# Row sums instead of tile sums, and two heads in one pass, in the attention of a one-core Trainium2 trunk layer

## The chip, the cores and the metric

The kernel is one launch on one core of a Trainium2 chip. The metric is the device time of that launch in microseconds, the median of the runs shown. The launch computes the layer for a prompt of 1,024 frames and, beside it, for eight running streams of 16 frames each (1,152 tokens in all). TensorE works on matmuls (PE; its weight loads are PEld), VectorE is DVE, ScalarE is ACT, GpSimd is POOL, and SP issues most DMAs.

## The reference

The change lies in the stick-breaking attention of the prompt, and in the last few lines of the layer:

```python
z = einsum('bthd,bshd->bhts', q, k) * SB_HEAD_DIM ** -0.5
mask = k_pos[None, :] < q_pos[:, None]
log_fail = where(mask, log_sigmoid(-z), 0.0)
after = cumsum(log_fail, axis=3, reverse=True) - log_fail      # sum over the later keys
a = where(mask, exp(log_sigmoid(z) + after), 0.0)
o = einsum('bhts,bshd->bthd', a, v)
...
y = x + rms_norm(merged @ w_out, g_post)
```

With softplus(z) = -log_sigmoid(-z), the logarithm of a weight is z minus the sum of softplus over this key and all later ones. There are 8 heads of 64, and all inputs and outputs are fp32.

## The kernel before

The eight heads are worked on as four pairs (`PAIRS`). For each pair the program runs an attention stage and then a recurrence stage (HGRN2); behind the four pairs come the gates, the branch products and the output product. Every engine has its own hand-written queue, and the engines meet only at semaphores; nothing reorders a queue, so a wait holds up all that stands behind it on its engine.

**The attention stage** has 24 steps, listed in `STEPS` as (wd, j, h): two windows of 512 queries (wd), the 128-key tiles j of a window from the latest to the first (4 tiles, then 8), and for each tile the two heads h of the pair. Tile rank `q` counts tiles already done for this head and window. On the diagonal only the columns from `first_col` on (384, 256, 128, 0) are worked on. The loop has 27 rounds (`B_STEPS`), since a step's parts are spread over several rounds n:

- PE, round n: the score product of step n into PSUM bank `Z[n % 3]` (L685, L686), half of the round's pieces of the next projection (L623; `B_PIECES` says how many pieces of 8 matmuls each round gets, 36 in all), then for step n - 2 the products that subtract the sums (L699): triangular `negtri` times the high and low halves `SPH`, `SPL` of the softplus tile, and an all -1 matrix times the sum `SUM` over the later tiles, as two halves `SUH`, `SUL`. After the other pieces comes the value product of step n - 3 (L739), in plain fp32: its weights are the values of both heads (128 columns), its output is 128 rows, of which only one head's 64 are used. So each head has an accumulator bank of its own (`OH`: banks 5 and 7).
- ACT, round n: E = exp(scores) (L1116), log(1 + E) (L1118), then the weights of step n - 2, exp of the finished bank (L1126), then the projection windows that ended (`window_recurrence`, `forget`).
- DVE, round n: softplus made safe (L1370), the diagonal's mask (L1374), high and low halves (L1381, L1383), for q > 1 the halves of the running sum (L1389, L1391). In places it also gates the window's output (L1401, two instructions of 64 partitions), copies the streams' inputs (round 12, L1415 to L1418), scans the decays (rounds 15 to 23, L1423), turns windows (L1254) and splits the next weights (L1244, L1246).
- POOL: masks the diagonal of the weights (L1678) and keeps the running sum of softplus tiles (`later_sum`, L1660 to L1670).

fp32r products ("rounded" halves) pass the array once; plain fp32 products show as two records.

**The end.** For each of three token windows, DVE scales and adds the residual for rows 0 to 2 and 3 to 5 (L1614, L1619), and POOL does rows 6 and 7 (`finish`, L1724, L1726); SP stores each group when it is done.

Of the kernel before, what the change touches and what calls it, by code (L numbers as in the profile page):

```python
# [165 lines left out]

def output_product(n):
# [15 lines left out]
def sum_rows_until(n):  # L183

    return sum(tile_rank(i) > 1 for i in range(n + 1))


SPLITS, SUM_SPLITS = rows_until(NS - 1), sum_rows_until(NS - 1)
# [12 lines left out]
def build(nc, xT, wch, ckT, cv, st, c1, c2, yT, okT, ov, osp, oss, spill):  # L201
    with ExitStack() as ctx:
# [69 lines left out]
        negones_r, _ = take("negones_r", [P, P], F32R)  # L272
# [6 lines left out]
        E = [take(f"E{i}", [P, QW])[0] for i in range(3)]  # L279
        SPH = [take(f"SPH{i}", [P, QW], F32R)[0] for i in range(2)]  # L280
        SPL = [take(f"SPL{i}", [P, QW], F32R)[0] for i in range(2)]
        SUM = [take(f"SUM{h}", [P, QW])[0] for h in range(2)]
        SUH = [take(f"SUH{h}", [P, QW], F32R)[0] for h in range(2)]
        SUL = [take(f"SUL{h}", [P, QW], F32R)[0] for h in range(2)]
        aw_o = off[0]
        Aw = [take(f"Aw{i}", [P, QW])[0] for i in range(2)]
# [50 lines left out]
        OH = (OB, XB)  # L337
# [45 lines left out]
        s_S = sem("later_sum")  # L383
        s_sph = sem("softplus_high")
        s_spl = sem("softplus_low")
        s_Sh = sem("later_sum_high")
        s_Sl = sem("later_sum_low")
# [81 lines left out]
        s_yg3 = sem("y_scaled_gpsimd")  # L469
        s_yo3 = sem("y_done_gpsimd")  # L470
# [18 lines left out]
        def attention_over(eng, p):  # L489

            need(eng, s_a, NS * (p + 1))
            need(eng, s_S, SUMS * (p + 1))
# [15 lines left out]
        def _(sp):  # L508
# [77 lines left out]
            for w in range(NW):  # L586
                for lo, hi in ((0, 3), (3, 6), (6, 8)):
# [15 lines left out]
        def _(pe):  # L603
# [64 lines left out]
            for p in range(PAIRS):  # L668
# [5 lines left out]
                for n in range(B_STEPS):  # L674
                    if n < NS:
# [5 lines left out]
                        need(pe, s_a, t - 2)  # L681

                        c0 = min(c0, QW // 2)
                        keys, queries = slice(j * P, (j + 1) * P), slice(wd * QW + c0, (wd + 1) * QW)
                        nc.tensor.matmul(Z[n % 3][:, c0:QW], KS[h][:, keys], QS[h][:, queries], start=True, stop=False)  # L685
                        nc.tensor.matmul(Z[n % 3][:, c0:QW], KS[h][:, keys], QL[h][:, queries],  # L686
# [4 lines left out]
                    if 2 <= n <= NS + 1:  # L691
# [6 lines left out]
                        def add(weights, rows, lo):  # L698
                            return nc.tensor.matmul(Z[m % 3][:, lo:QW], weights, rows[:, lo:QW], start=False, stop=True,  # L699
                                                    skip_group_check=True)  # L700

                        if q == 0:
                            pe.wait_ge(s_cr, 2)
                            pe.wait_ge(s_sp, t + 1)
                            i = add(negtri, E[m % 3], c0)
# [17 lines left out]
                    if n >= 3:  # L723
                        m = n - 3
                        wd, j, h = STEPS[m]
                        c0, t = first_col(m), NS * p + m
                        if m == 0:
                            need(pe, s_oc, 3 * p)
                            pe.wait_ge(s_te, 6 * p + 3)
                        if m == 1:  # L730
                            need(pe, s_kn, NT * p)
                            need(pe, s_knl, NT * p)
                            need(pe, s_hl, 3 * p)
                        if j == 4 * wd + 3:
                            need(pe, s_gA, 2 * p + wd)
                        pe.wait_ge(s_a, t + 1)
                        if diagonal(m):
                            pe.wait_ge(s_am, DIAGS * p + diagonals_until(m))
                        nc.tensor.matmul(OH[h][:, c0:QW], v_nat[:, j * P:(j + 1) * P], Aw[m % 2][:, c0:QW],  # L739
                                         start=(j == 4 * wd + 3), stop=(j == 0), skip_group_check=True).then_inc(s_av, 1)  # L740
# [198 lines left out]
        def _(act):  # L939
# [166 lines left out]
            for p in range(PAIRS):  # L1106
# [3 lines left out]
                for n in range(B_STEPS):  # L1110
                    if n < NS:
                        c0, t = first_col(n), NS * p + n
                        act.wait_ge(s_qk, t + 1)
                        need(act, s_cum, t - 2)
                        need(act, s_S, SUMS * p + (sums_until(n - 3) if n >= 3 else 0))
                        nc.scalar.activation(E[n % 3][:, c0:QW], Z[n % 3][:, c0:QW], ACT.Exp).then_inc(s_E, 1)  # L1116
                        act.wait_ge(s_E, t + 1)
                        nc.scalar.activation(E[n % 3][:, c0:QW], E[n % 3][:, c0:QW], ACT.Ln, bias=1.0).then_inc(s_L, 1)  # L1118
                    if 2 <= n <= NS + 1:
# [6 lines left out]
                        nc.scalar.activation(Aw[m % 2][:, c0:QW], Z[m % 3][:, c0:QW], ACT.Exp).then_inc(s_a, 1)  # L1126
# [110 lines left out]
        def _(dve):  # L1237
# [59 lines left out]

            def values_low(p, c):
# [34 lines left out]
            V.tensor_copy(negones_r[:, :], negones).then_inc(s_cr, 1)  # L1333
# [26 lines left out]
            for p in range(PAIRS):  # L1360

                recurrence_over(dve, p - 1, norm=False)
                late = []
                for n in range(B_STEPS):
                    if n < NS:

                        c0, t = first_col(n), NS * p + n
                        h, q, e = STEPS[n][2], tile_rank(n), E[n % 3]
                        dve.wait_ge(s_L, t + 1)
                        i = V.scalar_tensor_tensor(e[:, c0:QW], e[:, c0:QW], 88.0, Z[n % 3][:, c0:QW], ALU.min, ALU.max)  # L1370
# [14 lines left out]
                        if q > 1:  # L1385

                            cs = first_col(n - 2)
                            dve.wait_ge(s_S, SUMS * p + sums_until(n - 2))
                            V.tensor_copy(SUH[h][:, cs:QW], SUM[h][:, cs:QW]).then_inc(s_Sh, 1)  # L1389
                            dve.wait_ge(s_Sh, SUM_SPLITS * p + sum_rows_until(n))  # L1390
                            V.tensor_tensor(SUL[h][:, cs:QW], SUM[h][:, cs:QW], SUH[h][:, cs:QW].bitcast(F32),  # L1391
                                            ALU.subtract).then_inc(s_Sl, 1)
# [60 lines left out]
                for m in range(A_STEPS):  # L1453
                    if m == 0:

                        dve.wait_ge(s_Ls, 3 * p + 1)
                        dve.wait_ge(s_cr, 3)
# [150 lines left out]
            for w in range(NW):  # L1608

                y, x = yb[:, 0:6, w * WIN:(w + 1) * WIN], xres[:, 0:6, w * WIN:(w + 1) * WIN]  # L1610
                dve.wait_ge(s_yr, w + 1)
                dve.wait_ge(s_ev, OUT_W0 + 20 + 2 * w)
                for lo, hi in ((0, 3), (3, 6)):
                    V.tensor_tensor(y[:, lo:hi, :], y[:, lo:hi, :], yrs[w][:, None, :].broadcast_to([P, hi - lo, WIN]),  # L1614
                                    ALU.mult).then_inc(s_yg, 1)
                    dve.wait_ge(s_yg, 2 * w + (1 if lo == 0 else 2))
# [6 lines left out]
        def _(pool):  # L1623
# [26 lines left out]
            for p in range(PAIRS):  # L1650

                def later_sum(n):

                    h, q = STEPS[n][2], tile_rank(n)
                    c0, t = first_col(n), NS * p + n
                    src, dst = E[n % 3], SUM[h]
                    pool.wait_ge(s_sp, t + 1)
                    if q == 0:
                        need(pool, s_Sl, SUM_SPLITS * p + sum_rows_until(n))
                        G.tensor_copy(dst[:, c0:QW], src[:, c0:QW]).then_inc(s_S, 1)  # L1660
                        return
                    if q == 1:
                        pool.wait_ge(s_cum, t + 1)
                    else:
                        pool.wait_ge(s_Sl, SUM_SPLITS * p + sum_rows_until(n))
                    pool.wait_ge(s_S, SUMS * p + sums_until(n - 2))
                    lo = first_col(n - 2)
                    if lo > c0:
                        G.tensor_copy(dst[:, c0:lo], src[:, c0:lo])
                    G.tensor_tensor(dst[:, lo:QW], dst[:, lo:QW], src[:, lo:QW], ALU.add).then_inc(s_S, 1)  # L1670

                recurrence_over(pool, p - 1, norm=False)
                for n in range(B_STEPS):
                    if 2 <= n <= NS + 1 and diagonal(n - 2):
# [3 lines left out]
                        G.tensor_tensor(Aw[m % 2][:, c0:c0 + P], Aw[m % 2][:, c0:c0 + P], causal, ALU.mult).then_inc(s_am, 1)  # L1678
                    if 1 <= n <= NS and tile_rank(n - 1) == 1:
                        later_sum(n - 1)  # L1680
                    if n < NS and STEPS[n][1] > 0 and tile_rank(n) != 1:
                        later_sum(n)
# [37 lines left out]
            def finish(w):  # L1720
# [117 lines left out]
```

## Time and profile before

| | |
|---|---|
| median of 3 runs | 1159.7 us (1159.08 to 1160.31) |
| the profiled execution | 1159.81 us |
| its span, first to last instruction | 1158.0 us |
| mean granted TensorE clock | 0.991 |
| busy: PE, PEld, DVE, ACT, POOL | 1109.8, 1039.7, 739.9, 466.6, 278.6 us |

A span is the time from the first to the last instruction; 1.8 us lie around it. Busy time of PE includes the pipeline's tail of each matmul, so a busy PE is not a PE at its peak. The rows further down come from four views: windows (busy time in stretches), the chain of waits (what released what, back from the end), groups of instructions by line and shape, and the timeline.

### The profile page before, as it was taken

What the parts mean: (1) busy time and instruction counts of PE and PEld (TensorE: products, weight loads), DVE (VectorE), ACT (ScalarE), POOL (GpSimd) and SP (SyncE); (2) the same over time, 40 slices, a digit from 0 to 9 for tenths busy, and PEclk for the clock granted to TensorE, in tenths of its full rate; (3) what the DMA queues carried; (4) which work ended last, traced back from release to release, by engine and by line L of the source; (5) the groups of instructions that cost most, each with busy time, mean ns of one, the idle gap of its engine ahead of it and who ended that gap; (6) DMA issues with size and microseconds to landing.
All of it is one profiled execution on the core that took longest, in us unless ns stands there. A gap on an engine that the chain in (4) does not pass through costs nothing.

```text
span 1158.0 us, 17212 instructions
## 1 busy us (share of the span) xinstructions
PE 1109.8 (96%) x6486; PEld 1039.7 (90%) x6486; DVE 739.9 (64%) x1347; ACT 466.6 (40%) x923; POOL 278.6 (24%) x306
## 2 busy tenths in 40 slices
PE   3999999999999999999999999999999999999994
PEld 2899988999988999988999987999999999999993
DVE  7747986787986787986787995764332312352228
ACT  4345544155544155543146545346022232242221
POOL 2113422213422213422114422110211100121225
PEclk9999999999999999999999999999999999999997
DMA  6023021115021115021115021205111111111144
GB/s 241 19 71 117 19 91 55 39 46 164 19 92 55 40 39 171 20 91 55 39 40 171 19 91 55 101 19 179 56 37 37 54 39 37 43 49 37 38 182 163
DMA packets 41458, 84.89 MB, mean 73 GB/s; under 512 B 2080, under 2 KB 22176, under 8 KB 41248
## 3 DMA queue, kind: packets, MB, share of 16 engines
q1 hardware_dynamic: 40800, 81.43, 21.6%
q10 hardware_dynamic: 576, 2.36, 0.6%
q8 instruction: 52, 0.85, 0.3%
q14 instruction: 30, 0.25, 0.1%
HBM read 67.27 MB, written 16.52 MB: 72 GB/s over the span
## 4 chain that ended last, share of the span: by engine, by line
PE 88%; DVE 6%; ACT 2%; DMA 1%; issue 1%; SPq 0%; DVEq 0%; ACTq 0%
PE bank L623 56%; PE bank L909 9%; PE bank L699 5%; PE bank L739 5%; PE bank L832 2%; PE bank L855 2%; PE bank L686 2%; PE bank L685 2%; DVE xw L1344 1%; DVE imaskL L1303 1%; DVE yb L1614 1%; PE bank L873 1%; PE bank L783 1%; PE bank L761 1%; DVE St L1530 1%
## 5 line engine op out<-in xcount | busy, mean ns | idle before, releaser
L623 PE MATMUL bank<-xl,wh 128*128 128x384 f32 x1344 | 459.0, 342 | 6.7 <-DVE xl L1340 6.7
L623 PE MATMUL bank<-xh,wh 128*128 128x384 f32 x1344 | 454.9, 338 | 4.3 <-ACT xh L1090 3.5
L623 PE MATMUL bank<-xh,wl 128*128 128x384 f32 x1344 | 456.7, 340 | 0.0
L623 PEld LDWEIGHTS bank<-xl,wh 128*128 128x128 f32 x1344 | 253.5, 189 | 14.3 <-DVE xl L1340 8.1
L623 PEld LDWEIGHTS bank<-xh,wh 128*128 128x128 f32 x1344 | 253.8, 189 | 13.5 <-issue 10.6
L623 PEld LDWEIGHTS bank<-xh,wl 128*128 128x128 f32 x1344 | 253.9, 189 | 7.9 <-issue 4.2
L1244 DVE CAST wh<-wr 128x1024 fp32r<-128x1024 f32 x64 | 51.1, 798 | 102.3 <-PE bank L623 102.3
L1034 ACT ACTIVATE slot<-bank,ngate 128x384 f32<-128x384 f32 x48 | 27.7, 578 | 190.7 <-PE bank L623 188.0
L1701 POOL TENSOR_TENSOR imaskH<-i_nat,k 128x512 fp32r<-128x512 f32 (+1 forms) x36 | 50.5, 1407 | 188.1 <-PE bank L832 188.1
L1246 DVE TENSOR_TENSOR wl<-wr,wh 128x1024 fp32r<-128x1024 f32 x64 | 93.1, 1454 | 2.2
L1713 POOL TENSOR_TENSOR slot<-slot,slot 128x384 f32<-128x384 f32 x24 | 32.7, 1364 | 241.0 <-DVE slot L1579 240.8
L1116 ACT ACTIVATE E<-bank 128x512 f32<-128x512 f32 (+3 forms) x96 | 46.9, 489 | 96.6 <-PE bank L686 96.4
L739 PE MATMUL bank<-Aw,v_nat 128*128 128x512 f32 (+3 forms) x192 | 77.4, 484 | 0.0
L1578 DVE TENSOR_TENSOR slot<-bank,slot 128x384 f32<-128x384 f32 x24 | 13.4, 557 | 100.2 <-PE bank L909 100.2
L1670 POOL TENSOR_TENSOR SUM<-SUM,E 128x512 f32<-128x512 f32 (+3 forms) x64 | 60.2, 941 | 60.5 <-DVE SUL L1391 43.8
L1370 DVE SCALAR_TENSOR_TENSOR E<-E,bank 128x512 f32<-128x512 f32 (+3 forms) x96 | 52.6, 548 | 33.9 <-ACT E L1118 33.8
L909 PE MATMUL bank<-gl,wh 128*128 128x384 f32 x192 | 65.0, 339 | 0.0
L909 PE MATMUL bank<-gh,wh 128*128 128x384 f32 x192 | 65.0, 339 | 0.0
L909 PE MATMUL bank<-gh,wl 128*128 128x384 f32 x192 | 65.0, 339 | 0.0
L1126 ACT ACTIVATE Aw<-bank 128x512 f32<-128x512 f32 (+3 forms) x96 | 46.2, 481 | 42.3 <-PE bank L699 42.3
L1530 DVE SCALAR_TENSOR_TENSOR St<-St,gg,bank 128x128 f32<-128x128 f32 x128 | 44.3, 346 | 23.6 <-PE bank L855 15.8
L1303 DVE SCALAR_TENSOR_TENSOR imaskL<-i_nat,k,imaskH 128x128 fp32r<-128x128 f32 x160 | 53.5, 397 | 0.0
(193 smaller groups left out, 1749.1 us busy)
## 6 DMA issues: line engine op xcount, KB each, us to landing
wr<-wch SPq DMA_DIRECT2D x64, 512.0 KB, 3.7
KTc<-ckT SPq DMA_DIRECT2D x4, 2048.0 KB, 8.9
Vc<-cv SPq DMA_DIRECT2D x4, 2048.0 KB, 8.3
xw<-xT SPq DMA_DIRECT2D x6, 768.0 KB, 10.1
graw<-gated SPq DMA_DIRECT2D x8, 576.0 KB, 5.8
xres<-xT SPq DMA_DIRECT2D x1, 4608.0 KB, 16.6
yT<-yb SPq DMA_DIRECT2D x6, 576.0 KB, 3.0
okT<-kT ACTq DMA_DIRECT2D x4, 576.0 KB, 3.0
```

The source lines that it names most:

```text
L623: i = nc.tensor.matmul(CH[n % 2][:, 0:WIN], weights[:, k, :], rows[:, k, w * WIN:(w + 1) * WIN], start=(m == 0), stop=(m == 23))
L699: return nc.tensor.matmul(Z[m % 3][:, lo:QW], weights, rows[:, lo:QW], start=False, stop=True, skip_group_check=True)
L739: nc.tensor.matmul(OH[h][:, c0:QW], v_nat[:, j * P:(j + 1) * P], Aw[m % 2][:, c0:QW], start=(j == 4 * wd + 3), stop=(j == 0), skip_group_c ...
L909: i = nc.tensor.matmul(bk[:, 0:WIN], weights[:, t, :], rows[:, ROW_OF[t], w * WIN:(w + 1) * WIN], start=(m == 0), stop=(m == 11))
L1116: nc.scalar.activation(E[n % 3][:, c0:QW], Z[n % 3][:, c0:QW], ACT.Exp).then_inc(s_E, 1)
L1244: V.tensor_copy(wh[g % 2][:, :, :], wr[g % 3][:, :, :]).then_inc(s_whi, 1)
L1246: V.tensor_tensor(wl[g % 3][:, :, :], wr[g % 3][:, :, :], wh[g % 2][:, :, :].bitcast(F32), ALU.subtract).then_inc(s_wlo, 1)
L1303: i = V.scalar_tensor_tensor(imaskL[:, b0 + b, :], i_nat[:, c * P:(c + 1) * P], rows[:, b:b + 1], imaskH[:, b0 + b, :].bitcast(F32), ALU.m ...
L1370: i = V.scalar_tensor_tensor(e[:, c0:QW], e[:, c0:QW], 88.0, Z[n % 3][:, c0:QW], ALU.min, ALU.max)
L1530: V.scalar_tensor_tensor(St[(n + 1) % 8][:, :], St[n % 8][:, :], gg[:, n:n + 1], Z[b % 2][:, s * P:(s + 1) * P], ALU.mult, ALU.add).then_i ...
L1670: G.tensor_tensor(dst[:, lo:QW], dst[:, lo:QW], src[:, lo:QW], ALU.add).then_inc(s_S, 1)
L1701: G.tensor_tensor(imaskH[:, b0:b0 + blocks, :], i_nat[:, None, c * P:(c + 1) * P].broadcast_to([P, blocks, P]), rows[:, :, None].broadcast ...
```

## The change

- The running sum is no longer kept as a tile. Row 0 of a finished bank holds score minus the sum over all keys of this and the later tiles. ACT copies row 0 of the raw scores (`zr`) while it makes E, and when the weights are made DVE takes the difference of the two rows, which is minus the sum, and writes its high half to row 0 and its low half to row 32 of a zeroed tile `RT` (`later_row`: three instructions on one partition, 20 of the 24 steps). One product with `rows_r`, whose rows 0 and 32 are ones, takes the place of two with -1. POOL's `later_sum` goes, and so do `SUH`, `SUL` on DVE.
- The value product is made for both heads in every second round: two products with 64 weight columns each, one into rows 0 to 63 and one into rows 64 to 127 of the one bank `OB`. The gating is then one instruction.
- Bank 7 becomes a fourth score bank (`ZB`); E has two buffers and not three, Aw three and not two; waits change with them.
- At the end of the program DVE does all three row groups; POOL's `finish` goes.

```diff
+def row_col(n):
+    return min(first_col(n), QW // 2)
...
-        OH = (OB, XB)
+        ZB = (*Z, XB)
...
@@ SP, stores of y @@
-                    if lo < 6:
-                        sp.wait_ge(s_yo, 2 * w + lo // 3 + 1)
-                    else:
-                        sp.wait_ge(s_yo3, w + 1)
+                    sp.wait_ge(s_yo, 3 * w + i + 1)
...
@@ PE, round n @@
-                        need(pe, s_a, t - 2)
+                        need(pe, s_a, t - 3)
+                        if n >= 4:
+                            need(pe, s_S, SUMS * p + sums_until(n - 4))
...
                             add(negtri_r[:, :], SPH[m % 2], c0)
-                            cs = first_col(m - 2)
-                            if q == 1:
-                                pe.wait_ge(s_S, SUMS * p + sums_until(m - 2))
-                                add(negones, SUM[h], cs)
-                            else:
-                                pe.wait_ge(s_Sh, SUM_SPLITS * p + sum_rows_until(m))
-                                add(negones_r[:, :], SUH[h], cs)
-                                pe.wait_ge(s_Sl, SUM_SPLITS * p + sum_rows_until(m))
-                                add(negones_r[:, :], SUL[h], cs)
+                            pe.wait_ge(s_Sl, SUMS * p + sums_until(m - 2))
+                            add(rows_r[:, :], RT[h], row_col(m - 2))
                             pe.wait_ge(s_spl, SPLITS * p + rows_until(m))
                             i = add(negtri_r[:, :], SPL[m % 2], c0)
...
-                    if n >= 3:
+                    if n >= 4 and n % 2 == 0:
...
-                        nc.tensor.matmul(OH[h][:, c0:QW], v_nat[:, j * P:(j + 1) * P], Aw[m % 2][:, c0:QW],
-                                         start=(j == 4 * wd + 3), stop=(j == 0), skip_group_check=True).then_inc(s_av, 1)
+                        for h in range(2):
+                            r = slice(DH * h, DH * h + DH)
+                            nc.tensor.matmul(OB[r, c0:QW], v_nat[:, j * P + DH * h:j * P + DH * h + DH],
+                                             Aw[(n - 4 + h) % 3][:, c0:QW], start=(j == 4 * wd + 3), stop=(j == 0),
+                                             skip_group_check=True).then_inc(s_av, 1)
...
@@ ACT, round n @@
-                        need(act, s_cum, t - 2)
-                        need(act, s_S, SUMS * p + (sums_until(n - 3) if n >= 3 else 0))
+                        if n >= 2 and tile_rank(n - 2) == 0:
+                            act.wait_ge(s_cum, t - 1)
+                        elif n >= 2:
+                            act.wait_ge(s_spl, SPLITS * p + rows_until(n - 2))
...
+                        if STEPS[n][1] > 0:
+                            need(act, s_Sl, SUMS * p + (sums_until(n - 4) if n >= 4 else 0))
+                            nc.scalar.activation(zr[n % 4][0:1, row_col(n):QW], ZB[n % 4][0:1, row_col(n):QW], ACT.Copy)
...
-                        need(act, s_av, t - 1)
+                        need(act, s_av, t - 2)
...
@@ DVE @@
+            def later_row(p, m):
+
+                h, cols = STEPS[m][2], slice(row_col(m), QW)
+                row = zr[m % 4][0:1, cols]
+                dve.wait_ge(s_a, NS * p + m + 1)
+                V.tensor_tensor(row, ZB[m % 4][0:1, cols], row, ALU.subtract).then_inc(s_S, 1)
+                dve.wait_ge(s_S, SUMS * p + sums_until(m))
+                dve.wait_ge(s_rz, 2 * (p + 1))
+                V.tensor_copy(RT[h][0:1, cols], row).then_inc(s_Sh, 1)
+                dve.wait_ge(s_Sh, SUMS * p + sums_until(m))
+                V.tensor_tensor(RT[h][32:33, cols], row, RT[h][0:1, cols].bitcast(F32), ALU.subtract).then_inc(s_Sl, 1)
...
+                for h in range(2):
+                    V.memset(RT[h][:, :].bitcast(F32), 0.0).then_inc(s_rz, 1)
...
+                    if 2 <= n <= NS + 1 and STEPS[n - 2][1] > 0:
+                        later_row(p, n - 2)
...
-                            for g in range(2):
-                                r = slice(DH * g, DH * g + DH)
-                                i = V.tensor_tensor(zA[r, wd * QW:(wd + 1) * QW], OH[g][r, :], zA[r, wd * QW:(wd + 1) * QW],
-                                                    ALU.mult)
-                            i.then_inc(s_gA, 1)
+                            z = zA[:, wd * QW:(wd + 1) * QW]
+                            V.tensor_tensor(z, OB[:, :], z, ALU.mult).then_inc(s_gA, 1)
...
@@ DVE, end of the program; Y_ROWS = ((0, 3), (3, 6), (6, 8)) @@
-                for lo, hi in ((0, 3), (3, 6)):
+                for i, (lo, hi) in enumerate(Y_ROWS):
```

On POOL, `later_sum` with its calls and `finish` with its calls are taken out; the masks (L1678) and the sums of squares (L1718) stay. In the prologue `rows_r` is made by three memsets where `negones_r` was one copy.

## Rows read from the trace of the kernel before

**Rows 1.** Busy time by engine, the four attention stages added up, and their mean
```profile
sum 367.00, PE 367.00 PEld 326.54 DVE 297.01 ACT 198.78 POOL 126.12; mean PE 91.75 PEld 81.64 DVE 74.25 ACT 49.70 POOL 31.53
```

**Rows 2.** Chain of waits, first attention stage: shares by line; start, us, what
```profile
by line: PE bank L623 55.1%; PE bank L699 17.0%; PE bank L739 16.7%; PE bank L686 4.8%; PE bank L685 4.7%; PE bank L633 1.1%; PE bank L761 0.6%; PE bank L756 0.5%
...
83.83 0.12 PE bank L685
...
162.13 0.94 PE bank L699 x4
163.06 1.39 PE bank L623 x8
...
174.47 0.86 PE bank L739 x2
```

**Rows 3.** Chain of waits, start of the first recurrence stage
```profile
175.78 1.85 PE bank L761 x16
177.63 8.53 PE bank L623 x48
```

**Rows 4.** Timeline of VectorE, first attention stage: start us, us, instruction, idle before
```profile
88.33 0.69 DVE L1244 CAST wh<-wr 128x1024 fp32r<-128x1024 f32 x1
...
113.86 0.42 DVE L1370 SCALAR_TENSOR_TENSOR E<-E,bank 128x256 f32<-128x256 f32 x1 [2.82 <-ACT E L1118]
...
117.43 0.29 DVE L1374 TENSOR_TENSOR E<-E,k 128x128 f32<-128x128 f32 x1
...
122.27 0.64 DVE L1416 COPY kTs<-kT 128x128 f32<-128x128 f32 x1
...
123.25 0.21 DVE L1418 COPY zAs<-zA 128x128 f32<-128x128 f32 x1
...
164.63 0.68 DVE L1370 SCALAR_TENSOR_TENSOR E<-E,bank 128x512 f32<-128x512 f32 x1
165.34 0.43 DVE L1381 CAST SPH<-E 128x512 fp32r<-128x512 f32 x1
165.80 0.69 DVE L1383 TENSOR_TENSOR SPL<-E,SPH 128x512 fp32r<-128x512 f32 x1
166.41 0.42 DVE L1389 CAST SUH<-SUM 128x512 fp32r<-128x512 f32 x1
```

**Rows 5.** VectorE groups by line and shape: busy us, mean ns, idle before
```profile
L1370 DVE SCALAR_TENSOR_TENSOR E<-E,bank 128x512 f32<-128x512 f32 x48 | 32.5, 678 | 5.4 <-ACT E L1118 5.4
...
L1391 DVE TENSOR_TENSOR SUL<-SUM,SUH 128x512 fp32r<-128x512 f32 x32 | 22.2, 693 | 1.1
...
L1423 DVE TENSOR_TENSOR_SCAN lf<-k,lf 128x128 f32<-128x128 f32 x36 | 15.1, 418 | 0.0
L1389 DVE CAST SUH<-SUM 128x512 fp32r<-128x512 f32 x32 | 13.4, 420 | 0.0
...
L1401 DVE TENSOR_TENSOR zA<-bank,zA 64x512 f32<-64x512 f32 x16 | 11.0, 689 | 21.3 <-PE bank L739 20.8
...
L1391 DVE TENSOR_TENSOR SUL<-SUM,SUH 128x256 fp32r<-128x256 f32 x16 | 6.8, 426 | 0.6
L1370 DVE SCALAR_TENSOR_TENSOR E<-E,bank 128x256 f32<-128x256 f32 x16 | 6.7, 422 | 14.7 <-ACT E L1118 14.5
...
L1254 DVE COPY i_nat<-bank 128x384 f32<-128x384 f32 x12 | 6.4, 532 | 0.0
...
L1389 DVE CAST SUH<-SUM 128x256 fp32r<-128x256 f32 x16 | 4.6, 286 | 0.0
```

**Rows 6.** Timeline of VectorE at the end of the program
```profile
1136.55 1.36 DVE L1614 TENSOR_TENSOR yb<-yb,yrs 128x1152 f32<-128x1152 f32 x1 [1.09 <-ACT yrs L1220]
...
1140.74 2.95 DVE L1614 TENSOR_TENSOR yb<-yb,yrs 128x1152 f32<-128x1152 f32 x1
...
1152.14 1.36 DVE L1619 TENSOR_TENSOR yb<-yb,xres 128x1152 f32<-128x1152 f32 x1
```

**Rows 7.** Timeline of GpSimd at the same place
```profile
1145.43 2.79 POOL L1726 TENSOR_TENSOR yb<-yb,xres 128x768 f32<-128x768 f32 x1
```

More of the change, by code:

```diff
@@ L180, in rows_until @@
     return sum(tile_rank(i) > 0 for i in range(n + 1))
-def sum_rows_until(n):
-    return sum(tile_rank(i) > 1 for i in range(n + 1))
-SPLITS, SUM_SPLITS = rows_until(NS - 1), sum_rows_until(NS - 1)
+SPLITS = rows_until(NS - 1)
+def row_col(n):
+    return min(first_col(n), QW // 2)
 SW = PAST + P
@@ L271, in build @@
         negtri_r, _ = take("negtri_r", [P, P], F32R)
-        negones_r, _ = take("negones_r", [P, P], F32R)
+        rows_r, _ = take("rows_r", [P, P], F32R)
         bm, _ = take("bm", [P, NBLK + STREAMS])
@@ L277, in build @@
         bt_o = off[0]
-        E = [take(f"E{i}", [P, QW])[0] for i in range(3)]
+        E = [take(f"E{i}", [P, QW])[0] for i in range(2)]
         SPH = [take(f"SPH{i}", [P, QW], F32R)[0] for i in range(2)]
         SPL = [take(f"SPL{i}", [P, QW], F32R)[0] for i in range(2)]
[L282 to L286, printed above, removed]
+        RT = [take(f"RT{h}", [P, QW], F32R)[0] for h in range(2)]
+        zr = [take(f"zr{i}", [P, QW])[0] for i in range(4)]
+        aw_o = off[0] + 4 * QW
+        Aw = [take(f"Aw{i}", [P, QW])[0] for i in range(3)]
         hrs_s, _ = take("hrs_s", [P, P])
@@ L491, in attention_over @@
             need(eng, s_a, NS * (p + 1))
-            need(eng, s_S, SUMS * (p + 1))
+            need(eng, s_Sl, SUMS * (p + 1))
         def recurrence_over(eng, p, norm=True):
@@ L680, in _ @@
                             pe.wait_ge(s_qkl, 6 * (p + 1))
[L681 to L683 removed]
+                        if n == 3:
+                            need(pe, s_kn, NT * p)
+                            need(pe, s_knl, NT * p)
+                            need(pe, s_hl, 3 * p)
+                        need(pe, s_a, t - 3)
+                        if n >= 4:
+                            need(pe, s_S, SUMS * p + sums_until(n - 4))
+                        c0 = row_col(n)
                         keys, queries = slice(j * P, (j + 1) * P), slice(wd * QW + c0, (wd + 1) * QW)
[L685 to L686 removed]
+                        nc.tensor.matmul(ZB[n % 4][:, c0:QW], KS[h][:, keys], QS[h][:, queries], start=True, stop=False)
+                        nc.tensor.matmul(ZB[n % 4][:, c0:QW], KS[h][:, keys], QL[h][:, queries],
                                          start=False, stop=True).then_inc(s_qk, 1)
@@ L698, in add @@
                         def add(weights, rows, lo):
-                            return nc.tensor.matmul(Z[m % 3][:, lo:QW], weights, rows[:, lo:QW], start=False, stop=True,
+                            return nc.tensor.matmul(ZB[m % 4][:, lo:QW], weights, rows[:, lo:QW], start=False, stop=True,
                                                     skip_group_check=True)
                         if q == 0:
-                            pe.wait_ge(s_cr, 2)
+                            pe.wait_ge(s_cr, 3)
                             pe.wait_ge(s_sp, t + 1)
-                            i = add(negtri, E[m % 3], c0)
+                            i = add(negtri, E[m % 2], c0)
                         else:
@@ L1332, in _ @@
             V.tensor_copy(negtri_r[:, :], negtri).then_inc(s_cr, 1)
-            V.tensor_copy(negones_r[:, :], negones).then_inc(s_cr, 1)
+            V.memset(rows_r[:, :].bitcast(F32), 0.0).then_inc(s_cr, 1)
+            dve.wait_ge(s_cr, 2)
+            for r in (0, 32):
+                i = V.memset(rows_r[r:r + 1, :].bitcast(F32), 1.0)
+            i.then_inc(s_cr, 1)
             dve.wait_ge(s_mt, 1)
@@ L1677, in _ @@
                         pool.wait_ge(s_a, NS * p + m + 1)
[L1678 to L1682, printed above, removed]
+                        G.tensor_tensor(Aw[m % 3][:, c0:c0 + P], Aw[m % 3][:, c0:c0 + P], causal, ALU.mult).then_inc(s_am, 1)
                     for w12 in ended(B_PIECES[n]):
@@ L1730, in _ @@
                     add_square(k, w)
-            pool.wait_ge(s_xr, 16)
-            add_square(KT_N - 2, 0)
-            add_square(KT_N - 2, 1)
-            finish(0)
-            add_square(KT_N - 2, 2)
-            finish(1)
-            finish(2)
+            for w in range(NW):
+                add_square(KT_N - 2, w)
 def constants():
```

77 lines of the change are left out of this document (20 added, 57 removed).

## The prediction

> **What bounds the kernel now.** I read the windows view first, over the four attention stages, since nearly all of the change lies there: in 367.00 us PE is busy 367.00 us, DVE 297.01 (mean 74.25 of 91.75 a stage), ACT 49.70, POOL 31.53 [rows 1]. TensorE never pauses there. The chain of waits of the first stage agrees: each piece of it is a PE line; the sums (L699) hold 17.0% and the value products (L739) 16.7% of its 93 us [rows 2]. So removed PE work is worth its full length, until another queue needs longer than PE. The next fullest queue is DVE, and the change gives DVE more to do. The timeline of DVE then tells how its instructions follow each other, and the groups by shape what each costs. The last views are the end of the program on DVE and POOL.
>
> **PE work removed.** Value products: 16.7% of 93 us are 15.5 us a stage, 0.86 us at 512 columns [rows 2]. Two 64-column halves that overlap fully take half, 7.75 us less. The nearest row that shows strips side by side is the streams' score product: 8 products of 512 columns in four 32-column strips take 1.85 us [rows 3], where eight of 0.86 us one by one would take 6.9. Two rounds of 0.86 are 1.72; so 0.13 us goes on entering, and the 48 records behind take 8.53 us, where 8 take 1.39 [rows 2, 3], so 0.19 on leaving: 0.32 us a visit, 12 visits a stage, 3.8 us. Net -3.9 us a stage. Bounds: -7.75 (overlap, no cost of entering) and +3.8 (no overlap); I take the middle, since the row is of the same kind, fp32 in column strips.
>
> The Trainium skill (TensorE: Matmul & The Clock Gate, Packing small matmuls) says that matmuls start and end strictly in program order. By that rule the second half's first pass would wait for the first half's second one, and a pair would take three passes and not two: PE would need 3.9 us more a stage, and rival (a) below would end at 1145 us. The trace disagrees: sixteen records in 1.85 us leave no room for that order [rows 3].
>
> Sums: four products at 512 take 0.94 us [rows 2], so 0.235 each. One goes in 16 of 24 steps (eight at 512, four at 384, four at 256 columns, like 13 at 512): -3.05 us. For q = 1 two short passes become one; between 0 and one product's 0.235, counted as nothing. PE alone would then need 91.75 - 3.9 - 3.05 = 84.8 us a stage.
>
> **DVE work added.** A row of sums is three instructions on one partition. No row shows a one-partition operation. From above, the same columns on more partitions: the gating, which reads a bank too, takes 689 ns on 64 partitions, against 693 ns for a 128-partition subtraction, both 512 columns [rows 5]. So the number of partitions did not matter and columns do (426 ns at 256). From below, the shortest full row, a 128x128 copy of 0.21 us [rows 4]. I take the upper end, since 64 and 128 partitions cost the same.
>
> How instructions follow each other [rows 4]: one that needs the one before starts 0.03 us behind its end (164.63 + 0.68, then 165.34), an independent one 0.08 us ahead of it (165.80 + 0.69, then 166.41). With these, in us for 512, 384 (halfway) and 256 columns [rows 5]: softplus 0.71, 0.58, 0.45; high half 0.45, 0.38, 0.32; low half 0.61, 0.48, 0.35; a row of sums (subtract 0.72, copy 0.45, subtract 0.61) 1.78, 1.44, 1.12. A mask is 0.32 [rows 4].
>
> **The DVE queue from round 10 on.** Rounds 10 and 11: 0.45 + 0.32 + 0.32 + 0.35 + row 1.12 = 2.56 each. 12 and 13: 1.76 + 1.12 = 2.88. 14 and 15: 2.09 + 1.44 = 3.53. Rounds 16 to 23: 1.77 + 1.78 = 3.55 each, 28.4. Beside them nine scans of 0.34, three turns of 0.45, two weight splits of 1.86 (a cast of 0.69 [rows 4] and a subtraction of 1,024 columns, 8/9 of 1.36 [rows 6]), one gating of 0.61 where there were two, and the copies of round 12. These lasted 1.9 us; one took 0.64 us for a shape that took 0.21 a microsecond later [rows 4], while POOL was adding tiles. Without those adds I count 1.2. Sum: 5.1 + 5.8 + 7.1 + 28.4 + 3.1 + 1.35 + 3.7 + 0.6 + 1.2 = 56.3 us.
>
> Round 10's softplus started at 113.86 [rows 4], 30.0 us into the stage. PE is about 0.9 us ahead by then, but E of round 10 must now wait for the product of round 8's sums, half a round later; I take 29.6. From there DVE has no pause: ahead of each row of sums it has the next step's softplus and halves to do, 1.4 to 2.1 us, and ACT makes the weights that the row waits for in that time (0.6 us at most for 512 columns). The last row of sums (round 23) is thus ready at 29.6 + 56.3 - 0.3 (the scan behind it) = 85.6 us. Behind it PE has two sum products (0.47), two pieces of 1.39 and the last value pair (0.86 + 0.32): 90.1 us. POOL keeps its masks; I add 0.3 for collisions: **90.4 us** against 91.5 from the first score product (83.83) to the end of the last value product (174.47 + 0.86) [rows 2], 1.1 less a stage, 4.4 in all. PE would be through at 84.8; the rest of its gain becomes a wait for rows of sums.
>
> **Edits that I cost at nothing.** ACT's copies of score rows (20 a stage, at most an exponential of 512 columns) lie in a queue that is busy 49.70 of 91.75 us [rows 1]; they delay softplus, which waits in DVE's line anyway; with DVE free they would cost 0.5 us a round in latency that two rounds of lead cover. E's earlier reuse in rounds 2, 3, 10 and 11 holds up ACT's logarithm and the previous step's weights behind it by half a round; counted in round 10's start. PE's new wait ahead of the scores is for the first instruction of the same row of sums that the round's L699 needs; pieces and value products queue behind it. Clearing RT (twice per pair) fits where DVE waits for the first scores; without that cover about 0.6 us a pair. The prologue's memsets replace a copy. POOL's adds hide nothing. SP stores the same bytes in the same order.
>
> **The end.** DVE's scaling of 1,152 columns takes 1.36 us alone and 2.95 us while POOL works on its rows [rows 6, 7]. With DVE alone a window is 1.39 + 1.28 twice and, for 768 columns at two thirds, 0.96 + 0.85: 7.15 us. From 1136.55 two windows end at 1150.85, against 1152.14 + 1.36 = 1153.50 [rows 6]: -2.6 us. The last store shrinks, counted as nothing.
>
> **Sum.** The profiled execution took 1159.81 us, 0.1 above the median. 1159.8 - 4.4 - 2.6 = 1152.8, I say **1153 us**.
>
> **Rivals.**
> (a) Rows of sums are cheap and PE stays the bound. At the low end three instructions of 0.2 us are 0.6 and not up to 1.78; already at half price DVE is done ahead of PE. Then 4 x 6.7 and 2.6 us go: 1130 us. For it: nothing but the lower bound. 9%.
> (b) Slower: each row of sums costs DVE more than a tile would, since each of its instructions waits for the one before and the first for ACT. Rounds 10 to 23 hold 14 rows, 42 instructions: 0.1 us more on each is 4.2 us a stage, 16.8 in all: 1170 us. It decides from 0.04 us an instruction on (7.0 / 168). Against it: the same chain of cast and subtraction shows 0.03 us [rows 4], which is counted. 16%.
> (c) The halves do not overlap: PE needs 91.75 - 3.05 + 3.8 = 92.5 us and bounds again: 4 x 0.75 - 2.6, 1160 us, no change. Against it [rows 3]. 8%.
> (d) The end gets longer: DVE's instructions keep the mean of alone and beside POOL, 2.15 us, and carry POOL's rows too: two windows of 8.6 + 2.9 end 6 us later, not 2.6 earlier: 1161 us. 5%. The Trainium skill (Perfetto Trace Analysis, Optimizing Scalar/DVE Operations) advises the opposite of this edit, to offload a saturated DVE, if need be to GpSimd, but adds that this may not help as the two share a port. By the advice alone the end would lengthen; the rows side with the caveat [rows 6, 7].
>
> **Chances.** The forecast holds 62%, with a range of its own of 1145 to 1160 (10% on the rows' price is 2.5 us a stage, less below, where PE takes over). About 0.2% (2.3 us) is what can be told from no change. Faster by more: 0.53 of the 0.62, all of (a), half of (c), a little of (d): 0.67. Same: 0.08 + 0.04 + 0.04 + 0.01 = 0.17. Slower: 0.16, nearly all (b). The range leaves out (a) and the upper half of (b): 1141 to 1165.
>
> **What would show it.** Stages of about 90 us with DVE busy over 90% and PE pausing some 5 us at L699, longest near the last rounds; a one-partition subtraction of 512 columns near 0.69 us; both halves' records starting within a few ns of each other; DVE at the end at 1.36 us throughout. PE without pauses and 85 us a stage would prove (a); subtractions near 0.8 us, (b); value records one behind the other, (c).

## The result, and the profile after

The changed kernel takes 1170.12 us (median; 1167.48 to 1173.03) beside 1159.39 us for the kernel before: **0.95% slower**, ratio 1.0095 with a 95% interval of 1.0068 to 1.0122. The forecast was 1153 us with a range up to 1165, so sign and range were both missed. The profiled execution took 1173.03 us, its span is 1171.1 us against 1158.0 before: 13.1 us to explain.

The windows view shows where they are: one row for each attention stage, from the first score product to the end of the last value product (columns as in [rows 1], then the mean granted clock of TensorE).

```profile
83.71:179.34 95.63, 88.96 (x463) 72.70 (x462) 82.68 (x174) 53.83 (x125) 11.89 (x19) 0.98 0.22 73
262.38:356.88 94.50, 87.79 (x465) 71.53 (x463) 85.04 (x179) 55.05 (x129) 13.00 (x20) 1.00 0.26 86
439.93:536.30 96.37, 89.42 (x465) 73.03 (x463) 85.37 (x179) 55.04 (x129) 12.59 (x20) 0.98 0.27 85
619.36:716.94 97.58, 90.63 (x465) 74.01 (x463) 85.37 (x179) 55.05 (x129) 12.59 (x20) 0.97 0.26 84
sum 384.08, PE 356.81 PEld 291.27 DVE 338.46 ACT 218.98 POOL 50.07; mean PE 89.20 PEld 72.82 DVE 84.61 ACT 54.74 POOL 12.52
```

The four stages sum to 384.1 us where they took 367.0 [rows 1]; the same limits on the trace of before give 366.8, so +17.3. DVE is up from 74.25 to 84.61 us a stage, PE has pauses for the first time, and in three stages the clock is below 1.00. From the end of the fourth stage to the end of the span 4.2 us are gained: 17.3 - 4.2 = 13.1.

The chain of waits of the first stage, all TensorE before [rows 2], now runs through DVE, and the waits of TensorE name the two ends of a row of sums (line waited for; us over the whole launch, times, longest):

```profile
by line: PE bank L621 22.0%; issue 15.9%; DVE E L1388 8.3%; DVE zr L1303 7.9%; DVE SPH L1399 5.6%; DVE RT L1308 5.5%; PE bank L703 5.5%; DVE RT L1306 5.3%; PE bank L733 3.4%; DVE E L1392 3.2%; PE bank L689 2.6%; PE bank L756 1.9%; DVE lf L1
```
```profile
PE bank L703 <- DVE RT L1308: 12.7, 12, 2.7
PE bank L689 <- DVE zr L1303: 11.9, 20, 0.9
```

The groups of DVE by shape, the rows that answer to [rows 5]:

```profile
L1308 DVE TENSOR_TENSOR RT<-zr,RT 1x512 fp32r<-1x512 f32 x32 | 22.4, 700 | 1.1
L1303 DVE TENSOR_TENSOR zr<-bank,zr 1x512 f32<-1x512 f32 x32 | 21.5, 672 | 0.0
...
L1306 DVE CAST RT<-zr 1x512 fp32r<-1x512 f32 x32 | 13.3, 415 | 1.1
```

One partition costs what 128 do: 700, 672 and 415 ns. That price was right. What was not is how instructions follow each other, and how long they last beside GpSimd. The timeline of DVE in the first stage, from the softplus of round 10 to the last row of sums, with two of GpSimd's instructions there:

```profile
114.89 0.42 DVE L1388 SCALAR_TENSOR_TENSOR E<-E,bank 128x256 f32<-128x256 f32 x1 [0.82 <-ACT E L1118]
...
138.91 0.83 DVE L1308 TENSOR_TENSOR RT<-zr,RT 1x512 fp32r<-1x512 f32 x1
...
166.16 0.68 DVE L1308 TENSOR_TENSOR RT<-zr,RT 1x512 fp32r<-1x512 f32 x1
166.88 0.42 DVE L1432 TENSOR_TENSOR_SCAN lf<-k,lf 128x128 f32<-128x128 f32 x1
...
170.24 1.38 DVE L1401 TENSOR_TENSOR SPL<-E,SPH 128x512 fp32r<-128x512 f32 x1
171.54 0.67 DVE L1303 TENSOR_TENSOR zr<-bank,zr 1x512 f32<-1x512 f32 x1
...
172.70 0.68 DVE L1308 TENSOR_TENSOR RT<-zr,RT 1x512 fp32r<-1x512 f32 x1
```
```profile
138.70 0.49 POOL L1667 TENSOR_TENSOR Aw<-Aw,k 128x128 f32<-128x128 f32 x1 [3.88 <-ACT Aw L1126]
...
170.08 1.00 POOL L1639 TENSOR_TENSOR zB<-zB,tmpT 128x384 f32<-128x384 f32 x1 [6.40 <-ACT tmpT L959]
```

The scan needs nothing of L1308, yet it starts 0.04 us behind its end (166.84), not 0.08 ahead as an independent instruction did before [rows 4]. The SPL subtraction takes 1.38 us beside GpSimd, 0.69 alone, and the low half of a row 0.83 us beside a mask (L1667), 0.68 alone. All of this delays the last row: from the softplus of round 10 on, 31.2 us into the stage, DVE never pauses for as much as 0.1 us, and the last row is ready at 89.7 us. So DVE's queue is what TensorE waits for, as its timeline shows:

```profile
170.26 0.51 PE L703 MATMUL bank<-SPH,negtri_r 128*128 128x512 f32 x1 [0.17 <-DVE SPH L1399]
173.43 0.79 PE L703 MATMUL bank<-RT,rows_r 128*128 128x512 f32 x1 [2.67 <-DVE RT L1308]
...
175.09 0.52 PE L621 MATMUL bank<-xl,wh 128*128 128x384 f32 x1
...
177.12 0.34 PE L621 MATMUL bank<-xh,wh 128*128 128x384 f32 x1
...
178.26 1.08 PE L733 MATMUL bank<-Aw,v_nat 128*64 128x512 f32 x4
```
```profile
169.00:173.00 4.00, 1.59 (x6) 0.39 (x5) 3.86 (x7) 0.97 (x3) 1.00 (x1) 1.00 0.44 169
173.00:175.00 2.00, 1.57 (x4) 1.37 (x5) 1.90 (x7) 0.31 (x1) 0.00 (x0) 0.50 0.00 0
175.00:177.00 2.00, 2.00 (x9) 2.00 (x9) 1.08 (x4) 0.29 (x1) 0.00 (x0) 0.64 0.00 0
```

TensorE waits 2.67 us for RT, and behind that pause the granted clock (the windows' PEclk, third number from the end) is 0.50, 1.2 GHz: a piece's matmul takes 0.52 us where it takes 0.34 a little later. The value products overlap as forecast: four records, two passes of each half, take 1.08 us from the first start to the last end, where the two records of one product of the kernel before take 1.02 (174.31 to 175.33).

At the end DVE takes 1.36 us throughout and nothing beside GpSimd:

```profile
1153.77 1.36 DVE L1623 TENSOR_TENSOR yb<-yb,yrs 128x1152 f32<-128x1152 f32 x1 [2.39 <-ACT yrs L1220]
...
1167.28 0.96 DVE L1628 TENSOR_TENSOR yb<-yb,xres 128x768 f32<-128x768 f32 x1
```

Two windows take 1168.24 - 1153.77 = 14.5 us (forecast 14.3; before 16.95, [rows 6]). The span ends 2.9 us after DVE, before 4.5 us after it: behind DVE's last instruction SP now stores one group of two rows, where it had one of three and one of two to store.

### The profile page after: what moved, and what is told of

It is laid out like the page before. It is cut to its first block, busy times and chain, and to the rows that moved or that the text cites. A ratio compares the mean times of both kernels' runs of the same rounds, so it can differ in the third digit from the quotient of the medians.

```text
span 1171.1 us, 17168 instructions
## 1 busy us (share of the span) xinstructions
PE 1100.5 (94%) x6406; PEld 1005.7 (86%) x6406; DVE 775.2 (66%) x1467; ACT 487.2 (42%) x1003; POOL 185.8 (16%) x180
## 4 chain that ended last, share of the span: by engine, by line
PE 68%; DVE 20%; issue 7%; ACT 4%; DMA 1%; SPq 0%; DVEq 0%; ACTq 0%
PE bank L621 45%; PE bank L904 9%; DVE E L1388 3%; DVE zr L1303 3%; PE bank L827 2%; DVE SPH L1399 2%; DVE RT L1308 2%; PE bank L850 2%; DVE RT L1306 2%; PE bank L703 2%; PE bank L733 1%; DVE E L1392 1%; DVE xw L1360 1%; DVE imaskL L1315 1%; PE bank L689 1%
## 5 line engine op out<-in xcount | busy, mean ns | idle before, releaser
L1244 DVE CAST wh<-wr 128x1024 fp32r<-128x1024 f32 x64 | 43.5, 680 | 102.3 <-PE bank L621 102.3
L1667 POOL TENSOR_TENSOR Aw<-Aw,k 128x128 f32<-128x128 f32 x64 | 34.8, 544 | 172.4 <-ACT Aw L1126 172.4
L1401 DVE TENSOR_TENSOR SPL<-E,SPH 128x512 fp32r<-128x512 f32 (+2 forms) x80 | 53.2, 665 | 2.8
L689 PEld LDWEIGHTS bank<-QS,KS 128*128 128x128 f32 x96 | 17.9, 187 | 41.4 <-issue 31.3
```

The costliest lines, as they stand in the source:

```text
L1244: V.tensor_copy(wh[g % 2][:, :, :], wr[g % 3][:, :, :]).then_inc(s_whi, 1)
L1401: V.tensor_tensor(SPL[n % 2][:, c0:QW], e[:, c0:QW], SPH[n % 2][:, c0:QW].bitcast(F32), ALU.subtract).then_inc(s_spl, 1)
L1667: G.tensor_tensor(Aw[m % 3][:, c0:c0 + P], Aw[m % 3][:, c0:c0 + P], causal, ALU.mult).then_inc(s_am, 1)
```

## The experiments

The theory: DVE's queue is the bound, and it is longer than forecast by three things, the hold behind each write to row 32 of RT, DVE instructions beside GpSimd, and the clock that falls in the pauses these make. The rivals: TensorE's part went wrong; or the path from the weights over a row to the next sums bounds, whoever works on it.

**1. The value products alone.** In the kernel before, placed ahead of L699 so that two `Aw` buffers do.

```diff
-        OH = (OB, XB)
...
+                    if n >= 4 and n % 2 == 0:
...
+                        for h in range(2):
+                            r = slice(DH * h, DH * h + DH)
+                            nc.tensor.matmul(OB[r, c0:QW], v_nat[:, j * P + DH * h:j * P + DH * h + DH],
+                                             Aw[h][:, c0:QW], start=(j == 4 * wd + 3), stop=(j == 0),
```

> The kernel before with one part of the change alone: value products of both heads in the two column halves of one bank, ahead of the sums instead of at the round's end; the tile sums stay. Theory (VectorE's queue is what made the changed kernel slower, TensorE's part did what was forecast): TensorE is the bound here and each stage gets 3.9 us shorter, about 1144 us (1138 to 1150). Rival (switching into and out of the column halves costs TensorE as much as the overlap saves, and that is where the 10 us went): 1160 us or more.

1144.02 us beside 1158.67, ratio 0.9879 (0.9864 to 0.9894): a quarter of the gain is 3.7 us, against the forecast's 3.9 a stage. The rival is out. The halves overlap, and the cost of entering and leaving them was sized well.

**2. The end alone.**

```diff
-                for lo, hi in ((0, 3), (3, 6)):
+                for i, (lo, hi) in enumerate(Y_ROWS):
```

> The kernel before with the end alone changed: VectorE scales and adds all three row groups. Theory: the end gets 2.6 us shorter as forecast, about 1157 us. Rival (VectorE at the end becomes the longer path): 1159 to 1161 us.

1155.20 us, ratio 0.9975 (0.9965 to 0.9986): a gain of 1.6 to 4.1 us, the forecast's 2.6 in it. So two of the three parts of the change gain 16 to 18 us (experiment 7 has them together), and the row sums take these back and 11 us more.

**3. No change of quadrant** (a group of 32 partitions). The low half goes back to row 0 of `zr`.

```diff
-                V.tensor_tensor(RT[h][32:33, cols], row, RT[h][0:1, cols].bitcast(F32), ALU.subtract).then_inc(s_Sl, 1)
+                V.tensor_tensor(row, row, RT[h][0:1, cols].bitcast(F32), ALU.subtract).then_inc(s_Sl, 1)
```

> The changed kernel, but the low half of a row of sums is written back to row 0 of its own buffer and not to row 32 of RT (the sums then keep only their rounded high half; as many instructions, columns and products as before). Theory (each write to row 32 holds up the next VectorE instruction by about 0.12 us, 20 rows a stage, and VectorE is the bound): 0.12 x 20 x 4 = 9.6 us less than the changed kernel, about 1160 us (1158 to 1163). Rival (the missing time is collisions with GpSimd and waits for ScalarE): no change, 1170 us.

1155.61 us, ratio 0.9970 (0.9959 to 0.9981): 14.5 us below the changed kernel's 1170.1, more than expected (1158 to 1163). The timeline of DVE shows the direct cause in two rows, the windows what it did:

```profile
164.07 0.68 DVE L1308 TENSOR_TENSOR zr<-zr,RT 1x512 f32<-1x512 f32 x1
164.68 0.41 DVE L1432 TENSOR_TENSOR_SCAN lf<-k,lf 128x128 f32<-128x128 f32 x1
```
```profile
83.87:175.17 91.30, 87.12 (x463) 71.54 (x462) 80.09 (x174) 53.49 (x125) 12.90 (x19) 1.00 0.23 76
...
432.81:524.28 91.47, 87.27 (x465) 71.60 (x463) 82.43 (x179) 54.69 (x129) 14.06 (x20) 1.00 0.28 89
607.33:700.39 93.06, 88.83 (x465) 73.17 (x463) 82.47 (x179) 54.69 (x129) 14.05 (x20) 0.98 0.27 88
```

The same scan behind the same subtraction now starts 0.07 us ahead of its end. Over all 80 rows the next instruction starts 31 ns behind the end in the changed kernel and 71 ns ahead of it here: 0.10 us a row, 20 rows, 2.0 us a stage. The rest has two parts. The clock stays at 1.00 in three stages, and where it falls the same work takes 93.06 and not 91.47 us, so a fall costs 1.6 us. And instructions meet GpSimd at other moments (SPL 693 ns in the mean, 768 in the changed kernel), as two rows beside the pair at 170.08 above show:

```profile
168.03 0.69 DVE L1401 TENSOR_TENSOR SPL<-E,SPH 128x512 fp32r<-128x512 f32 x1
```
```profile
168.08 1.49 POOL L1639 TENSOR_TENSOR zB<-zB,tmpT 128x384 f32<-128x384 f32 x1 [6.26 <-ACT tmpT L959]
```

In the changed kernel GpSimd starts 0.16 us ahead of the subtraction and DVE takes 0.69 us longer; here the subtraction starts 0.05 us ahead and GpSimd takes 0.49 us longer. Each stage has this meeting once. Beside the masks DVE loses 0.2 to 0.5 us a stage less. Together with the 2.0 us of the hold these come to about 3 us, and the last row is ready 3.0 to 3.3 us earlier in each stage.

**4. Low halves on GpSimd.**

```diff
-                V.tensor_tensor(RT[h][32:33, cols], row, RT[h][0:1, cols].bitcast(F32), ALU.subtract).then_inc(s_Sl, 1)
...
+                        G.tensor_tensor(RT[h][32:33, cols], zr[m % 4][0:1, cols], RT[h][0:1, cols].bitcast(F32),
+                                        ALU.subtract).then_inc(s_Sl, 1)
```

> The changed kernel, but GpSimd makes the low half of each row of sums. Theory (VectorE's queue is the bound): VectorE loses 8 x 0.70 + 4 x 0.56 + 8 x 0.43 = 11.3 us and the 2.4 us behind the writes to row 32 in each stage, so it needs about 80 us, TensorE bounds again at about 85, and 4 x 10.7 us go: about 1127 us, up to 1145 if GpSimd's subtractions are late or slow VectorE down. Rival (TensorE waits for the length of the path from weights over the row back to the sums, whoever makes it): that path gets longer here, so 1170 us or more.

1143.76 us, ratio 0.9873 (0.9857 to 0.9890), stages of 88.9 to 89.2 us: within the expectation's upper bound, but 17 us above its first figure. TensorE now waits 7.5 us in all for GpSimd's rows, and DVE's instructions last 5.7 to 6.1 us a stage longer beside them (each against the shortest of its line and shape).

**5. No low halves.**

```diff
-                dve.wait_ge(s_Sh, SUMS * p + sums_until(m))
-                V.tensor_tensor(RT[h][32:33, cols], row, RT[h][0:1, cols].bitcast(F32), ALU.subtract).then_inc(s_Sl, 1)
```

> The changed kernel without the low half of the row sums (row 32 of RT stays zero, so the sums keep only their rounded high half): 20 VectorE instructions fewer in each stage. Theory (VectorE's queue is the bound and TensorE gets what was forecast for it): VectorE loses 11.3 us and 2.4 us behind the writes to row 32 in each stage, TensorE alone bounds at 85 to 87 us, about 1130 us (1126 to 1140). It also tells how much of the 1143.8 with GpSimd's low halves was GpSimd's doing. Rival (the rows' path through three engines bounds, not the queue): 0.7 us shorter in a round, no more than 1160 us.

1129.45 us, ratio 0.9735 (0.9715 to 0.9754). The sum row of its stages:

```profile
sum 339.77, PE 339.77 PEld 287.51 DVE 287.06 ACT 217.09 POOL 52.03; mean PE 84.94 PEld 71.88 DVE 71.76 ACT 54.27 POOL 13.01
```

PE never pauses and needs 84.94 us a stage; the forecast's figure for PE alone was 84.8. So TensorE's part of the sum was right to 0.2 us, and what is above 85 us in the changed kernel comes with DVE's queue: its length, and the clock that falls in the pauses it makes.

**6. No masks by GpSimd.**

```diff
-                        G.tensor_tensor(Aw[m % 3][:, c0:c0 + P], Aw[m % 3][:, c0:c0 + P], causal, ALU.mult).then_inc(s_am, 1)
```

> The changed kernel without GpSimd's masks on the diagonal of the weights (the weights of a query's own and later keys in its diagonal tile are left in). Theory (slow VectorE instructions beside GpSimd's masks are a part of the miss, 16 a stage): some 0.5 to 1.4 us a stage, and where TensorE then pauses less before the last sums its clock stays up, 1 us more: 1158 to 1167 us. Rival (the masks cost VectorE nothing, all of the miss is the writes to row 32): 1170 us.

1162.14 us, ratio 1.0021 (1.0010 to 1.0033), 8 us below the changed kernel; the stages sum to 374.7 and not 384.1 us. The last row of the first stage is ready 87.8 us into the stage (171.10 + 0.68 - 83.94), in the changed kernel 89.7: the masks delay it by 1.8 us, and in the other stages by 1.9 to 2.3. That is what DVE's instructions beside the masks lose in the changed kernel: 1.8 to 2.3 us a stage, against the shortest of their line and shape. The pause ahead of the last sums is as long as before (2.67 to 2.68 us), and the clock still falls behind it in three stages.

**7. The two parts without row sums.** Edits 1 and 2 together.

> The kernel before with the two parts of the change that need no row sums: value products in column halves and one bank, and VectorE alone at the end. Both theories: the two gains add up, 1159.4 - 15 - 3.5 = about 1141 us (1138 to 1144).

1143.02 us, ratio 0.9848 (0.9823 to 0.9872): the gains add up. It computes all that the kernel before does, and is faster than both.

**8. High halves on ScalarE.**

```diff
-                V.tensor_copy(RT[h][0:1, cols], row).then_inc(s_Sh, 1)
...
+                        nc.scalar.activation(RT[h][0:1, cols], zr[m % 4][0:1, cols], ACT.Copy).then_inc(s_Sh, 1)
```

> The changed kernel, but ScalarE makes the high half of each row of sums, one round later, and VectorE's low half stands behind the next softplus. The computation is the same. Theory (VectorE's queue is the bound): VectorE loses 8 x 0.45 + 4 x 0.38 + 8 x 0.32 = 7.7 us a stage, TensorE's pauses get too short for its clock to fall, and a stage takes 86 to 88 us: about 1136 us (1128 to 1144). Rival (the path from the weights over the row to the sums bounds): that path is one ScalarE instruction and a round longer, 1165 us or more.

1144.29 us, ratio 0.9868 (0.9847 to 0.9888): just above the range expected. The path got a round longer and the kernel 26 us faster, so the path did not bound the changed kernel. Stages take 89.1 to 89.3 us at full clock and not 86 to 88: TensorE still waits for DVE's low halves (11.1 us in 20 waits).

**9. High halves on ScalarE, low halves on GpSimd.** Both edits, one round later.

> The changed kernel with the high halves of the row sums on ScalarE and the low halves on GpSimd, both one round later; VectorE keeps one subtraction a row. The computation is the same. Theory (VectorE's queue is the bound): some 20 us a stage leave that queue, of which GpSimd's reads of SBUF give back about 4 by slowing VectorE's casts and masks; TensorE bounds again at 85 to 87 us a stage: 1130 to 1138 us. Rival (with both halves elsewhere the path from the weights to the sums, two more engines and a round longer, is what TensorE waits for): 1144 us or more.

1165.01 us beside 1165.91 for the kernel before in the same session, ratio 0.9990 (0.9974 to 1.0006), with stages of 93.4 to 94.3 us. The theory's number was over 20 us too low, and the time fell on the rival's side. TensorE's waits, then one instruction of GpSimd and of DVE side by side:

```profile
PE bank L703 <- POOL RT L1672: 21.4, 24, 2.9
```
```profile
148.40 1.27 POOL L1672 TENSOR_TENSOR RT<-zr,RT 1x512 fp32r<-1x512 f32 x1 [2.49 <-ACT RT L1124]
```
```profile
148.45 1.51 DVE L1401 CAST SPH<-E 128x512 fp32r<-128x512 f32 x1
```

GpSimd's subtraction on one partition makes a cast of DVE last 1.51 us and not 0.43. Beside its 20 subtractions DVE's instructions last 12.7 to 13.5 us a stage longer, where about 4 were expected, so most of what left DVE's queue came back. TensorE waits for GpSimd's rows, and behind the longest of these pauses the clock falls in all four stages. The path from DVE to the sums also has one engine more in it than in experiment 8. How much of the time is the path and how much the slowed DVE was not tried.

**10. Neither hold nor masks.** Edits 3 and 6 together.

> The changed kernel with both suspected costs taken away: low halves of the sums written back to row 0 of their own buffer (not used by the sums), and no masks of GpSimd on the diagonal of the weights. Theory (the forecast of 90.4 us a stage failed by these two and by the clock that fell in the longer pauses, and by nothing else): stages of 89 to 90.5 us, 1147 to 1152 us in all, the clock at full level in all four. Rival (something else in the ledger is wrong as well): stages of 92 us or more, 1157 us or more.

1152.43 us beside the same 1165.91, ratio 0.9883 (0.9844 to 0.9922). Its stages:

```profile
83.69:174.88 91.19, 88.10 (x463) 73.08 (x462) 78.43 (x174) 53.39 (x125) 3.55 (x3) 0.98 0.24 76
258.94:348.76 89.82, 86.63 (x465) 71.65 (x463) 80.65 (x179) 54.48 (x129) 4.58 (x4) 1.00 0.29 91
432.82:523.85 91.03, 88.00 (x465) 72.93 (x463) 80.62 (x179) 54.45 (x129) 4.59 (x4) 0.98 0.29 90
607.94:697.60 89.66, 86.59 (x465) 71.59 (x463) 80.62 (x179) 54.47 (x129) 4.55 (x4) 1.00 0.28 91
```

At full clock 89.8 and 89.7 us, where 90.4 were forecast with 0.3 for collisions. Without the two costs the ledger of the prediction holds to 0.7 us a stage. The clock still fell in two stages, against the expectation, and cost 1.4 us in each.

## Why the prediction was wrong

**What held.** TensorE's side (84.8 forecast, 84.94 measured in experiment 5; value products -3.9 and -3.7 a stage), the price of one-partition instructions, that DVE becomes the bound with PE waiting at L703 longest near the last rounds (its busy share is 86 to 90%, not over 90), and DVE's time at the end. PE's pauses are 6.7 to 7.0 us a stage where some 5 were forecast; about half of them stand ahead of the scores (L689), a wait that was counted as nothing. Rival (c), halves that do not overlap, is out by experiments 1 and 5.

**The step that failed** is "How instructions follow each other" in the DVE queue. It took from [rows 4] that an independent instruction starts 0.08 us early, and let this hold behind every row of sums, whose third instruction it priced at 0.61 us. Behind a write to partition 32 it does not: experiment 3 changes that write alone, and the next instruction moves by 0.10 us, 8.2 us over 80 rows. It is not the tile `RT` that does it: in experiment 5, where DVE writes only its row 0, the next instruction starts 0.07 us early. The trace of before had such a hold outside the rows that the prediction used: the gating in two halves of 64 partitions, and the softplus behind it.

```profile
115.55 1.39 DVE L1401 TENSOR_TENSOR zA<-bank,zA 64x512 f32<-64x512 f32 x2
116.98 0.42 DVE L1370 SCALAR_TENSOR_TENSOR E<-E,bank 128x256 f32<-128x256 f32 x1
```

The two last 0.69 us each [rows 5] and 1.39 together, with no overlap, and the softplus starts 0.04 us behind the second (116.94), the same 0.04 as behind a row of sums. The Trainium skill gives it as a model (VectorE: DVE Perf Modes, Two Vector instructions with no wait between them): an instruction waits until every earlier Vector instruction has finished if an input or its output starts in another group of 32 partitions than the last access to the same memory did. The trace agrees, with 166.84 and 166.88 in the changed kernel against 164.75 and 164.68 in experiment 3. The prediction didn't draw on that section.

**Two more terms were too small.** Collisions with GpSimd stood at 0.3 us a stage in the forecast. In the changed kernel DVE's instructions last 2.8, 3.2, 3.6 and 3.6 us longer in the four stages than the shortest of their line and shape, 13.1 us in all: more than the hold. The masks hold 1.8 to 2.3 us of that a stage (experiment 6 gives them back), the meeting of SPL with GpSimd's product (L1639) 0.7 (experiment 3). And no term stood for the clock: behind the pause ahead of the last sums it fell in three of the four stages. From the last row to the end of the stage the four took 5.96, 4.57, 6.15 and 7.35 us, so the falls cost 5.8 us in all.

In the first stage the softplus of round 10 was forecast at 29.6 us and started at 31.2, with both costs away at 29.6; the last row was forecast at 85.6 us, measured at 89.7, and with both costs away at 85.0 (168.05 + 0.68 - 83.69); from there to the end 4.5 were forecast, 6.0 measured, 4.6 in experiment 3 at full clock. Over four stages: 361.6 us forecast, 384.1 measured, 361.7 with both costs away. Of the 22.5 us between the first two, the hold is 8.2, collisions 11.9 beyond the 1.2 forecast, and the clock 5.8; the rest of the ledger was some 3.4 us too long. That 361.7 and 361.6 agree so well is in part luck: two falls of the clock, 1.4 us each, make up for a ledger that was some 0.7 us a stage too long.

**Rival (b)** gave 1170 us, the time that came, but by luck. It put 0.1 us on each of 42 instructions because they wait for one another, and an instruction that needs the one before starts 0.03 us behind it, as was counted; only the one behind each third instruction pays 0.10. The rest of the miss is collisions and clock, which (b) does not have. **The end** gained 4.2 us in the trace and not 2.6: the smaller stores behind DVE's last instruction, "counted as nothing", are the other 1.6. **Edits costed at nothing** hold as far as they were tried: ScalarE's copies and E's earlier reuse leave PE without a pause when DVE has time (experiment 5).

What stays open: which pauses let the clock fall. The second stage of the changed kernel has the pause of the first and keeps its clock, as its timeline and the window behind show. In experiment 6 the same pause was followed by a fall in three stages of four, in experiments 3 and 10 one of 2.07 us in one and in two of four.

```profile
352.36 0.50 PE L703 MATMUL bank<-RT,rows_r 128*128 128x512 f32 x1 [2.68 <-DVE RT L1308]
```
```profile
352.00:354.00 2.00, 1.64 (x9) 1.55 (x10) 1.83 (x7) 0.60 (x1) 0.00 (x0) 1.00 0.00 0
```

Open too: which term of the ledger was too long.

## What to carry to other kernels

When work moves to a queue that then becomes the bound, a tenth of a microsecond on each instruction decides: read from the trace what each new instruction follows, in which partitions it starts and who runs beside it, and give a changed start quadrant a cost of its own. Try the parts of a change one by one: here two of three gained 1.5% together, and the third took back more. Count against a relief what the helper costs the queue that it relieves, and what it adds to the path: with one half of the rows moved the kernel is 2.2% faster than the changed one, with both moved 1.0% (1.0095 against 0.9873 and 0.9990 of the kernel before).

## What the runs showed of the hardware

- One partition costs VectorE what 128 cost (672 ns for a subtraction of 512 columns, 693 ns on 128 partitions). On GpSimd such a subtraction on one partition took 1.27 us, and it slowed a VectorE cast beside it from 0.43 to 1.51 us.
- Behind a write to partition 32 the next VectorE instruction started 0.03 us after its end (30 to 32 ns in all 80 places of the changed kernel), behind one to partition 0 0.07 us ahead of it (69 to 73 ns in all 80 of experiment 3).
- Of a two-input VectorE subtraction and a GpSimd product that met, the one that started second lasted longer: 1.38 us and not 0.69 on VectorE in the changed kernel, 1.49 us and not 1.00 on GpSimd in experiment 3, once in each of the four stages.
- TensorE's clock was granted at 0.50 (1.2 GHz) right behind a pause of 2.67 us in one stage and stayed at 1.00 behind one of 2.68 us in the next.
- A pair of 64-column value products of 512 columns in plain fp32 took 1.08 us from first start to last end, where one of 128 columns took 1.02.
